# Second attention: fp32 scores become three one-pass products of high and low parts

**Trace summary.** The page is one execution under the profiler, slowest core; times in us unless marked ns, Lnnn a source line. Parts: engine busy times, 40 slices in busy tenths (PEclk is TensorE's granted clock), DMA queues, the critical chain, the costliest instruction groups (busy, mean ns, idle before and its releaser), DMA issues.

```text
span 896.9 us, 12872 instructions
## 1 busy us (share of the span) xinstructions
PE 889.4 (99%) x4488; PEld 732.2 (82%) x4488; DVE 398.5 (44%) x690; ACT 343.4 (38%) x693; POOL 497.5 (55%) x515
## 2 busy tenths in 40 slices
PE   9999999999999999999999999999999999999998
PEld 7889887777779888876779888888888888888887
DVE  2753485677742743866667511111111112223672
ACT  4333403567715130566648532222222223233421
POOL 7988785321475877923336554444444445555453
PEclk9999999999999999999999999999999999999999
DMA  6342363212222422321013332233222323233213
GB/s 219 118 140 85 104 169 98 66 48 94 72 74 72 137 94 82 107 71 48 25 48 94 117 119 94 94 99 102 102 94 94 117 94 94 94 97 105 72 56 117
DMA packets 29467, 85.77 MB, mean 96 GB/s; under 512 B 5192, under 2 KB 8160, under 8 KB 29424
## 3 DMA queue, kind: packets, MB, share of 16 engines
q1 hardware_dynamic: 24528, 78.65, 26.7%
q10 hardware_dynamic: 4896, 6.53, 2.6%
HBM read 80.93 MB, written 2.10 MB: 93 GB/s over the span
## 4 chain that ended last, share of the span: by engine, by line
PE 96%; DVE 1%; ACT 1%; issue 1%; POOL 1%; ACTq 0%; POOLq 0%; DVEq 0%
PE bank L505 28%; PE bank L507 28%; PE bank L506 28%; PE bank L562 5%; PE bank L750 2%; PE bank L1085 2%; PE bank L849 1%; POOL w_lo L458 1%; PE bank L841 1%; PE bank L878 1%; ACT h L1486 0%; DVE negmax L2032 0%; PE bank L729 0%; DVE h L2039 0%; ACT PT L1330 0%
## 5 line engine op out<-in xcount | busy, mean ns | idle before, releaser
L458 POOL TENSOR_TENSOR w_lo<-raw,w_hi 128x256 fp32r<-128x256 f32 (+1 forms) x420 | 409.6, 1004 | 205.7 <-ACT w_hi L1330 199.8
L505 PE MATMUL bank<-aT_hi,w_hi 128*128 128x512 f32 (+1 forms) x584 | 225.8, 387 | 0.0
L507 PE MATMUL bank<-aT_hi,w_lo 128*128 128x512 f32 (+1 forms) x584 | 222.4, 381 | 0.0
L506 PE MATMUL bank<-aT_lo,w_hi 128*128 128x512 f32 (+1 forms) x584 | 222.2, 380 | 0.0
L505 PE MATMUL bank<-w_hi,aT_hi 128*128 128x512 f32 (+3 forms) x576 | 218.3, 379 | 0.5 <-POOL w_lo L458 0.4
L507 PE MATMUL bank<-w_hi,aT_lo 128*128 128x512 f32 (+3 forms) x576 | 213.0, 370 | 0.0
L506 PE MATMUL bank<-w_lo,aT_hi 128*128 128x512 f32 (+3 forms) x576 | 212.9, 370 | 0.0
L450 POOL TENSOR_SCALAR w_hi<-raw 128x1024 fp32r<-128x1024 f32 x70 | 77.3, 1105 | 173.7 <-PE bank L507 142.9
L1330 ACT ACTIVATE w_hi<-raw 128x1024 fp32r<-128x1024 f32 x70 | 74.1, 1060 | 231.4 <-PE bank L507 218.5
L507 PEld LDWEIGHTS bank<-aT_hi,w_lo 128*128 128x128 f32 x584 | 109.8, 188 | 20.9
L505 PEld LDWEIGHTS bank<-aT_hi,w_hi 128*128 128x128 f32 x584 | 110.2, 189 | 19.9 <-issue 0.2
(11 more groups left out here) (228 smaller groups left out, 887.6 us busy)
## 6 DMA issues: line engine op xcount, KB each, us to landing
raw<-in_weights SPq DMA_DIRECT2D x141, 512.0 KB, 3.3
x<-in_x ACTq DMA_DIRECT2D x4, 512.0 KB, 5.3
y_out<-x SPq DMA_DIRECT2D x7, 256.0 KB, 4.1
x<-in_x SPq DMA_DIRECT2D x3, 512.0 KB, 8.0
g_post<-in_gains ACTq DMA_DIRECT2D x3, 512.0 KB, 3.4
k_twice<-k_twice ACTq DMA_DIRECT2D x2, 512.0 KB, 5.7
x<-in_x SPq DMA_DIRECT2D x2, 256.0 KB, 3.9
raw<-in_weights SPq DMA_DIRECT2D x2, 256.0 KB, 4.2
```

Of the source, the lines that this page charges most:

```text
L458: lo = nc.gpsimd.tensor_tensor(w_lo[:, s, at], raw[:, r, at], w_hi[:, s, at].bitcast(F32), ALU.subtract)
L505: mm(out, st_hi, mv_hi, start=start, stop=False)
L506: mm(out, st_hi, mv_lo, start=False, stop=False)
L507: return mm(out, st_lo, mv_hi, start=False, stop=stop)
```

**Starting point.**

- time, median of 3 (lowest to highest): 899.24 us (898.68 to 899.51)
- profiled execution: its time, its span: 898.62 us, 896.9 us
- TensorE busy, granted clock: 889.4 us (99%), 0.999
- VectorE, ScalarE, GpSimd busy: 398.5 (44%), 343.4 (38%), 497.5 us (55%)
- TensorE's share of the chain that ended last: 96%
- turns of Q on TensorE: from 383.24 us on, 32 in 3.66 us
- first score of the second attention: 386.73 us
- last rotation of Q on VectorE: starts 382.14 us
- V's last copy and eight copies of turned Q on ScalarE: from 383.43 us on, 9 in 4.49 us
- reciprocal root on ScalarE ahead of the attention: two instructions, 387.75 to 388.24 us

**Reference program.**

```python
q = (rmsnorm(c_q_raw, q_norm) @ w_uq).reshape(B, S, H, NOPE_DIM + ROPE_DIM)   # H = 8, 64 + 32
kv = (rmsnorm(c_kv_raw, kv_norm) @ w_ukv).reshape(B, S, H, NOPE_DIM + V_DIM)
k_nope, v = kv[..., :NOPE_DIM], kv[..., NOPE_DIM:]
q_rope = apply_rope(q[..., NOPE_DIM:], cos[:, :, None, :], sin[:, :, None, :])
k_rope = apply_rope(k_rope_raw, cos, sin)                                     # one for all heads
q_full = concatenate([q[..., :NOPE_DIM], q_rope])
k_full = concatenate([k_nope, broadcast(k_rope)])
s = where(causal, q_full @ k_full.T * scale, min)
out = softmax(s) @ v
```

**Modification.** The scores of the second attention become three products of parts. K: the high parts are ScalarE's copies out of PSUM, which it made before too, now rounded (`k2_high`); the low parts are VectorE's subtractions (`k2_low`), eight of 64x512. K's rotated part is split once and its low part is spread to the heads by two DMAs. Q: ScalarE copies each turned head (`q2_high`), VectorE subtracts (`q2_low`): five heads ahead of the attention, three in its first three steps. VectorE, not ScalarE, now frees the banks of `uk`, `krT` and `q2T`, and `q2T` takes the banks in another order. On VectorE two splits of the convolution move ahead of Q's rotations, K's low parts come right behind the rotations and the group norm's sum of squares behind those; on ScalarE the group norm's root moves ahead of the copies of Q. In both attentions the piece of the other product goes ahead of the values where both fall into one step. Two loads (`g_post`, `pe_raw`) move to a later place, because the low parts use their room or its neighbours.

```diff
     for i in range(4):
-        tiles["uk", i] = (1 + i, "act", CH["uk"] if i == 3 else None)
+        tiles["uk", i] = (1 + i, "dve", CH["uk"] if i == 3 else None)
     for i in range(MLA_H):
-        tiles["q2T", i] = ((2, 1, 0, 4, 5, 6, 3, 7)[i], "act", None)
+        tiles["q2T", i] = ((2, 1, 0, 5, 3, 4, 6, 7)[i], "dve", None)
...
# TensorE
                     done = m - LAG - 1
-                    if done >= 0 and done % (2 * T) == 2 * T - 1:
+                    pair_done = done >= 0 and done % (2 * T) == 2 * T - 1
+                    if pair_done:
+                        if m < steps:
+                            beside(m)
                         values(done // T - 1)
...
                     if m < steps:
-                        beside(m)
+                        if not pair_done:
+                            beside(m)
...
             def mla_score(out, i, qb, kw):
-                mm(out, q2T[0:QK2, i, qb * P:(qb + 1) * P], k2T[0:QK2, i, 0:kw], start=True, stop=False)
+                at = slice(qb * P, (qb + 1) * P)
+                if qb == 0:
+                    pe.wait_ge(q2_hi, i + 1)
+                    pe.wait_ge(q2_lo, i + 1)
+                mm(out, q2_high[0:QK2, i, at], k2_high[0:QK2, i, 0:kw], start=True, stop=False)
+                mm(out, q2_low(i)[0:QK2, at], k2_high[0:QK2, i, 0:kw], start=False, stop=False)
+                mm(out, q2_high[0:QK2, i, at], k2_low(i)[0:QK2, 0:kw], start=False, stop=False)
+
+            pe.wait_ge(k2_rope_hi, 2)
+            pe.wait_ge(k2_rope_in, 32)
+            pe.wait_ge(k2_hi, MLA_H)
+            pe.wait_ge(k2_lo, MLA_H)
...
-                              first=lambda m: pe.wait_ge(drained["act"], tiles["q2T", 2][3][1]),
+                              first=lambda m: pe.wait_ge(drained["dve"], tiles["q2T", 2][3][1]),
...
# ScalarE
             for i in range(4):
                 full(act_, ("uk", i))
-                own(copy(k2T[0:HD, 2 * i, :], tbank(("uk", i))[0:HD, :]))
-                drain(("uk", i), copy(k2T[0:HD, 2 * i + 1, :], tbank(("uk", i))[HD:P, :]))
+                copy(k2_high[0:HD, 2 * i, :], tbank(("uk", i))[0:HD, :]).then_inc(k2_hi, 1)
+                copy(k2_high[0:HD, 2 * i + 1, :], tbank(("uk", i))[HD:P, :]).then_inc(k2_hi, 1)
             for t in range(T):
                 full(act_, ("uv", t))
                 drain(("uv", t), copy(v2[:, t, :], tbank(("uv", t))[:, :]))
-            heads_out("q2T", MLA_H, QK2, q2T)
             rsqrt(slice(60, 64))
+            for i in range(MLA_H):
+                full(act_, ("q2T", i))
+                copy(q2_high[0:QK2, i, :], tbank(("q2T", i))[0:QK2, :]).then_inc(q2_hi, 1)
...
# VectorE
             V.sem_inc(sqs_made, 1)
+            conv_lo(2)
+            conv_lo(3)
             for t in range(T):
                 dve.wait_ge(drained["act"], tiles["uq", t, 1][3][1])
...
             V.sem_inc(roped, 1)
+            for i in range(4):
+                for n, r in enumerate((slice(0, HD), slice(HD, P))):
+                    dve.wait_ge(k2_hi, 2 * i + n + 1)
+                    V.tensor_tensor(k2_low(2 * i + n)[0:HD, :], tbank(("uk", i))[r, :],
+                                    k2_high[0:HD, 2 * i + n, :].bitcast(F32), ALU.subtract).then_inc(k2_lo, 1)
+                dve.wait_ge(k2_lo, 2 * i + 2)
+                order[0] += 1
+                assert tiles["uk", i][3] == ("dve", order[0])
+                V.sem_inc(drained["dve"], 1)
             full(dve, ("ssc", 0))
             drain(("ssc", 0), V.reduce_sum(stat[:, 0, 60:64], tbank(("ssc", 0))[:, :].rearrange("p (a b) -> p a b", b=P),
                                            axis=AX_X))
-            conv_lo(2)
-            conv_lo(3)
             dve.wait_ge(drained["dve"], order[0])
             own(V.tensor_tensor(stat[:, 0, 60:64], stat[:, 0, 60:64], stat[:, 2, 4:8], ALU.mult))
-            rsqrt(slice(60, 64), 512)
+            mean_square(slice(60, 64), 512)
+
+            def q2_low_part(i):
+                dve.wait_ge(q2_hi, i + 1)
+                V.tensor_tensor(q2_low(i)[0:QK2, :], tbank(("q2T", i))[0:QK2, :],
+                                q2_high[0:QK2, i, :].bitcast(F32), ALU.subtract).then_inc(q2_lo, 1)
+                dve.wait_ge(q2_lo, i + 1)
+                order[0] += 1
+                assert tiles["q2T", i][3] == ("dve", order[0])
+                V.sem_inc(drained["dve"], 1)
+
+            def q2_late(m):
+                if m < 3:
+                    q2_low_part(5 + m)
+
+            for i in range(3):
+                q2_low_part(i)
+            roots(slice(60, 64))
             V.tensor_tensor(stat[:, 3, 60:64], stat[:, 3, 60:64], stat[:, 3, 4:8], ALU.mult).then_inc(group_rsqrt, 1)
+            for i in range(3, 5):
+                q2_low_part(i)
...
-            softmax_attention(FOX_H * T, MLA_H, mla_pair)
+            softmax_attention(FOX_H * T, MLA_H, mla_pair, q2_late)
```

More of the change, by code:

```diff
@@ L133, in psum_tiles @@
         if j == 1:
-            tiles["krT", 0] = (n % 8, "act", None)
+            tiles["krT", 0] = (n % 8, "dve", None)
             n += 1
@@ L212, in hybrid_kernel @@
         w_lo = sb("w_lo", [P, SLOTS, CW], F32R)
+        g_post_at = (nc.sbuf_base + 31) // 32 * 32
         g_post = sb("g_post", [P, D])
+        k2_low_last = nc.alloc_sbuf_tensor_at("k2_low_last", [P, 2, S], F32R, offset=g_post_at)
         g_row = sb("g_row", [KD, P])
@@ L229, in hybrid_kernel @@
         q_high = nc.alloc_sbuf_tensor_at("q_high", [P, Q_RING, S], F32R, offset=arena_at)
+        q2_high = nc.alloc_sbuf_tensor_at("q2_high", [P, MLA_H, S], F32R, offset=arena_at + 4 * 8200)
+        k2_high = nc.alloc_sbuf_tensor_at("k2_high", [P, MLA_H, S], F32R, offset=arena_at + 4 * 12296)
+        k2_low_first = nc.alloc_sbuf_tensor_at("k2_low_first", [P, MLA_H - 2, S], F32R, offset=arena_at)
         lat_parts = nc.alloc_sbuf_tensor_at("lat_parts", [P, 2, 4, S], F32R, offset=arena_at + 4 * 8200)
@@ L288, in hybrid_kernel @@
         q2 = ar(5124, T, UQ_W)
-        q2T = ar(8200, MLA_H, S)
-        k2T = ar(12296, MLA_H, S)
         v2 = ar(16392, T, S)
@@ L353, in hybrid_kernel, with q2_low, k2_low @@
         pgate_made, out_made = sem("pgate_made"), sem("out_made")
+        k2_rope_hi, k2_rope_lo, k2_rope_in = sem("k2_rope_hi"), sem("k2_rope_lo"), sem("k2_rope_in")
+        k2_hi, k2_lo, q2_hi, q2_lo = sem("k2_hi"), sem("k2_lo"), sem("q2_hi"), sem("q2_lo")
+        def q2_low(i):
+            return (aT_lo if i % 2 else aT_hi)[:, i // 2, :]
+        def k2_low(i):
+            return k2_low_first[:, i, :] if i < MLA_H - 2 else k2_low_last[:, i - MLA_H + 2, :]
         def full(eng, key):
@@ L1399, in qk_rows @@
                     nc.scalar.sem_inc(drained["act"], 1)
[L1401 to L1405, removed]
             def heads_hi(name, dst, scale, made):
@@ L1416, in _ @@
             qk_rows("fq", 0)
-            act_.dma_start(g_post[:, :], gains_d[3, :, :]).then_inc(g_post_in, 16)
             act_.dma_start(g_col2[:, :], gains_d[1, 0, :].rearrange("(k p) -> p k", p=P),
@@ L1637, in _ @@
                     full(act_, ("krT", 0))
[L1638 to L1642, removed]
+                    copy(k2_high[HD:QK2, 0, :], tbank(("krT", 0))[0:ROPE, :]).then_inc(k2_rope_hi, 1)
+                    act_.wait_ge(k2_rope_hi, 1)
+                    copy(k2_high[HD:QK2, 1:, :], k2_high[HD:QK2, 0:1, :].bitcast(F32)
+                         .broadcast_to([ROPE, MLA_H - 1, S])).then_inc(k2_rope_hi, 1)
             split_hi(aT_hi[:, 7, :], y[:, 3, :], col("gc", 3))
@@ L1648, in _ @@
                                              QK2 ** -0.5))
+            act_.wait_ge(k2_rope_lo, 1)
+            act_.wait_ge(mix_lo, 6 * T + KD + 9)
+            rope_low = k2_low_last[HD:QK2, 0:1, :].bitcast(F32)
+            act_.dma_start(k2_low_first[HD:QK2, :, :].bitcast(F32), rope_low.broadcast_to([ROPE, MLA_H - 2, S]))\
+                .then_inc(k2_rope_in, 16)
+            act_.dma_start(k2_low_last[HD:QK2, 1:2, :].bitcast(F32), rope_low).then_inc(k2_rope_in, 16)
             for i in range(4):
                 full(act_, ("uk", i))
-                own(copy(k2T[0:HD, 2 * i, :], tbank(("uk", i))[0:HD, :]))
-                drain(("uk", i), copy(k2T[0:HD, 2 * i + 1, :], tbank(("uk", i))[HD:P, :]))
+                copy(k2_high[0:HD, 2 * i, :], tbank(("uk", i))[0:HD, :]).then_inc(k2_hi, 1)
+                copy(k2_high[0:HD, 2 * i + 1, :], tbank(("uk", i))[HD:P, :]).then_inc(k2_hi, 1)
             for t in range(T):
@@ L1665, in out2c_out @@
             def out2c_out(m):
+                if m == (MLA_H - 2) * T:
+                    act_.dma_start(pe_raw, pt_d).then_inc(pt_in, 16)
+                if m == MLA_H * T:
+                    act_.dma_start(g_post[:, :], gains_d[3, :, :]).then_inc(g_post_in, 16)
                 if m % 4 == 0 and 0 < m <= 32:
@@ L1673, in out2c_out @@
                                                 stat[:, 3, 60 + t:61 + t]))
-            act_.wait_ge(mix_lo, 6 * T + KD + 9)
```

(12 more changed lines are left out.)

**Effect.** Change in run time: +0.86%.

The changed kernel takes 906.91 us (median of 5, 906.79 to 907.22) against 899.26 us: a ratio of 1.0086, interval 1.0075 to 1.0097. It is 7.65 us slower, nearly three times the 2.6 us that were forecast. The profiled execution's span grew from 896.9 to 905.2 us, by 8.3 us.

A forecast was written before the change was run, and what follows sets the result against it. The prediction took TensorE to bound the kernel (96% of the chain of waits). It summed 899.2 - 4.0 saved + 6.7 added = 901.9 us and forecast 901.8 us, range 898.8 to 905.0.

The forecast's parts named there:

- VectorE's queue: Between rotations and second attention: splits, eight K subtractions, mean, root and Q low parts delay the first score until 392.7 us.
- the delay of the first score: Ahead of the second attention: TensorE's first score, at 386.7 us before, waits until 392.7, adding 6.0 us.
- the saving: On TensorE in both attentions: cheaper scores (2.6 us) and the piece ahead of the values (about 1.4 us) save 4.0 us.
- The scores were to save 2.6 us: Second attention: three one-pass products take a head's four widths from 2.17 to some 1.85 us; eight heads save 2.6 us.
- Moving a piece of the other product ahead of the values: Both attentions: it fills TensorE's waits before the values, three times in the first, less in the second; saves about 1.4 us.
- the first steps: Start of the second attention: two more low parts and three late ones hold up the first softmax steps by 0.7 us.
- The clock: Risk outside the sum: if TensorE's granted clock, 0.999 so far, falls in the wait, the time gets some us worse.

**Why the prediction was right and wrong.**

The main cause: the change puts sixteen subtractions on VectorE, eight of K's low parts behind 13.6 us of rotations (369.55 to 383.19) and the first three of Q's ahead of the first score, and TensorE has nothing else to do meanwhile. The first score came 8.75 us later. With all sixteen subtractions left out the kernel took 899.34 us, 0.5 us above the kernel before (898.86), where the changed kernel stood 7.65 us above it.

**Right: the direction and the mechanism.** The prediction said slower, because VectorE's queue of rotations, K subtractions, mean, root and Q low parts sets the first score. With the rotations of two of the four row tiles left out the first score came 7.1 us earlier and the time fell by 5.8 us, to 901.16. With V's last tile moved off the bank that K holds, the waits only changed their place, and the time stayed at 907.19. What failed is the size of three terms: 901.8 us were forecast and 906.91 measured. All three were off to the same side, the first by the most.

**Wrong by size: the delay of the first score, "6.0 us".** It was 8.75. The prediction's queue, from the rotations to the first score at 392.7 us, ended at 395.40, and the trace of the changed kernel gives the difference step by step. The subtractions began at 383.33 and not 382.9 us (0.4 us). The eight took 6.07 us, not 5.3: each takes 0.69 us on 64 partitions and they start 0.76 us apart, where 0.61 to 0.69 had been counted (0.8 us). The Trainium skill ("VectorE: DVE Perf Modes", section "Why `tensor_reduce` can't reduce along partition axis") says that each partition is a lane of its own; half as many partitions at the same 0.69 us agree. The Trainium skill ("VectorE: DVE Perf Modes", section "The TRN2 errata — SBUF-src ops pay a fixed extra latency per instruction") gives 691 ns for an fp32 sum of two tensors of 512 elements; 0.69 us here, with one of the two in PSUM, agrees. Sum of squares and mean took 0.1 us more. Then VectorE waited 1.76 us for ScalarE's first high part of Q, where 1.2 had been reckoned for root and copy (0.6 us): the prediction placed TensorE's wait at the turns of Q, but it began earlier, as V's last tile takes a K bank, and that held V's last copy on ScalarE, and with it the root, until 391.4 us. Q's low parts came 0.85 us apart, not the 0.73 reckoned (0.2 us). And the first score started 0.60 us behind the third of them, where nothing had been counted. With V's last tile on another bank the first score came 14.08 us behind V's third tile and not 15.04, so that bank, with the clock that falls in the wait for it, is about 1 us of the delay.

**Wrong by size: the saving, "4.0 us".** It came to about 2.3 us, an estimate: 0.95 us in the first attention, and in the second the 0.23 us that were left and the 1.1 us that its first steps lost. The scores were to save 2.6 us. A 512-wide score did go from 0.86 to 0.70 us and a head's four from 2.17 to 1.88, summed from the starts of its scores to those of its masks. But each step's way from mask to next score grew by 0.02 us (0.86 to 0.88 behind the widest), and a pair of heads went from 15.03 to 14.64 us: 0.39 us, or 1.6 us over four pairs had every pair got it. The last pair did not: it went from 14.01 to 13.32 us, and took 13.31 where only the order of piece and values was changed. Moving a piece of the other product ahead of the values was to save 1.4 us, three times in the first attention and less in the second; the waits that it fills were 0.16, 0.16 and 0.58 us in the first. This move alone, put on the kernel before, made the first attention 0.97 us shorter and the second 0.20 us longer; its total, 898.32 against 898.86 us, does not resolve either.

**Wrong by size: the first steps, "0.7 us".** The later low parts of Q were to hold up the first softmax steps by that much. The first three heads' steps took 1.23 us more than before up to the first values (17.29 to 18.52), 0.69 us of them the piece that moved ahead of these values and 0.54 us a true loss, in spite of some 0.6 us that three heads' scores save: so about 1.1 us, an estimate.

**The clock, "some us worse".** The prediction left it out of the sum, as a risk. It fell to 0.50, but that cost little: with TensorE kept busy in all its waits the granted clock stayed at 1.000 and the kernel took 906.47 us, 0.44 us less, within the intervals. At 0.50 TensorE was slow, but VectorE was nearly as late: where VectorE released the first score, it started 0.41 to 0.42 us behind the third low part, which would have been 395.22 us in the changed kernel; behind TensorE's slow turns it started at 395.40.

**What stays open.** The single share of each K and Q subtraction was not measured apart; they were taken out together. That the 0.02 us per step comes from the third weight load was not tried, nor what K's low parts would cost between the rotations and not behind them, though K's high parts were in place at 378.55 us, before the rotations ended.

**What to carry to other kernels.**

When a fast engine's number format is bought with preparation on a slower one, price the preparation as a queue: when the slower engine can begin, how many instructions stand in line, and what the fast engine does until the last of them. Whoever hands the freeing of a buffer from an engine that was early to one that is late must look up every next user of that buffer, not only the one that the change is about. A wait that is moved is not removed: with V's last tile on another bank, 6.0 us of waiting came back as 3.2, 2.6 and 0.7 us. And a saving is looked for stage by stage: here 0.95 us in the first attention did not show behind it, as the changed kernel's trace entered it 0.85 us later.

**What the runs showed of the hardware.**

A fall of the granted clock can land behind the waits that went ahead of it. In the run with V's last tile on another bank TensorE waited 3.21, 2.57 and 0.69 us, was at work again from 395.69 us on, and was granted 0.70 from 396 to 398 us and 0.50 from 398 to 400; first score to first values then took 19.89 us, where the changed kernel, whose fall came ahead of its first score, took 18.52. Filling only the longest wait with 52 idle turns moved the fall and gained nothing (907.81 us); filling all three removed it (granted clock 1.000).
